# A two-layer hybrid decoder step: the odd layer's transposes in one pass, the gate rank's weight parts side by side

### Which function is being tuned?

```python
def gla_chunked(q, k, v, gk, s0):
    ...
    b = jnp.cumsum(gk, axis=2)
    b_last = b[:, :, -1:]
    qd = q * jnp.exp(b)
    kd = k * jnp.exp(-b)
    att = jnp.einsum('bnchd,bnjhd->bnhcj', qd, kd)
    att = jnp.where(jnp.tril(jnp.ones((C, C), dtype=bool)), att, 0.0)
    o_intra = jnp.einsum('bnhcj,bnjhe->bnche', att, v)
    delta = jnp.einsum('bnjhd,bnjhe->bnhde', k * jnp.exp(b_last - b), v)
    ...
    o_inter = jnp.einsum('bnchd,bnhde->bnche', qd, s_starts.swapaxes(0, 1))
    return (o_intra + o_inter).reshape(B, T, H, DV), s_final

def gla_mixer(zq, zk, zv, zg, zr, s0, w_alpha_up, b_alpha, out_gain, chunked):
    ...
    gk = jax.nn.log_sigmoid((zr @ w_alpha_up + b_alpha).astype(jnp.float32)) / GLA_TAU
    fn = gla_chunked if chunked else gla_recurrent
    o, s = fn(q, k, v, gk, s0.astype(jnp.float32))
    o = rms_norm(o, out_gain).reshape(B, T, GLA_WIDTH).astype(zv.dtype) * jax.nn.silu(zg)

def mixer_even(...):
    z = h @ w_in
    q = rope(rms_norm(zq.reshape(B, T, A_HEADS, HEAD_DIM), q_gain), pos)
    k = rope(rms_norm(zk.reshape(B, T, A_KV_HEADS, HEAD_DIM), k_gain), pos)
    attn = swa_prompt(q, k, v, sinks)        # swa_sample for the 8 decode tokens
    conv_y, new_conv = short_conv(zc * zh, conv_prev, conv_w)
    y = jnp.concatenate([attn, zb * conv_y], axis=-1) @ w_out

def mixer_odd(...):
    z = h @ w_in
    zq, zk, zv, zg, zr, zp = jnp.split(z, [o1, o2, o3, o4, o5], axis=-1)
    oc, new_s = gla_mixer(zq, zk, zv, zg, zr, gla_s0, w_alpha_up, b_alpha, gla_gain, is_prompt)
    od, new_pool = pool_mix(zp, pool_prev, pool_prev_valid, w_pool, pool_scale)
    y = jnp.concatenate([oc, od], axis=-1) @ w_out

def run_trunk(...):      # DEPTH 2: layer 0 is even, layer 1 is odd
    x = x + y
    x = x + swiglu(rms_norm(x, prm['norm_ffn'][layer]), w_gate[layer], w_up[layer], w_down[layer])
```

### What does the change do?

The gate rank's unit is now rounded and subtracted for its 16 columns alone, and the high and low parts lie side by side in one tile of 32 columns. The same matmul with `xh` gives both products and one with `xl` is added, in groups of two; `zr` and `wup` have 32 rows, with `w_alpha_up` loaded twice, so that the next product adds the two halves. `k2_T` and `v_T` make all 128-column transposes first and then the 8-column ones, these too as transposes. `gla_out` makes its seven products in the order within, within, before, before, before, within, within. `out_T` uses transposes by the identity; VectorE multiplies the attention output and `dS` by the norm factor in place, at steps 57 and 58, and the diagonal tiles go. The two calls of `out_T` stand behind units 60 and 64 (were 59 and 63), with what follows them moved along. In the even layer the rotation of each group is done in two steps of the loop, with looser waits of TensorE, and parts of the first half's convolution come one or two units later.

```diff
...
         attS = put("attS", [P, 8, CH], after("kdiag"))
-        zr = put("zr", [16, T], after("attS"))
+        zr = put("zr", [32, T], after("attS"))
         qz = put("qz", [P, GH, NB * 2 * NB], after("zr"))
...
         assert after("pst") <= end_a, (after("pst"), end_a)
-        dgo = put("dgo", [P, 2 * GH, P], after("ext"))
-        assert after("dgo") <= after("vf")
         oT = [z.rearrange("p c t -> p (c t)")[:, 2 * GDV * (h % 2):2 * GDV * (h % 2 + 1)]
...
         dS = put("dS", [CH + 2 * NB, GDV], reg_b)
-        dgd = small[:, 16:32]
         osum, oroot, ovar = small[:, 32:41], small[:, 42:51], small[:, 52:61]
...
         dmix = put("dmix", [P, 2, T], after("tree"))
-        wup = put("wup", [16, 512], after("dmix"))
+        wup = put("wup", [32, 512], after("dmix"))
         sqj = put("sqj", [P, GDV], after("wup"))
...
 
+        def is_rank(n):
+
+            return n in (U_ODD + ODD_FIRST[1], U_ODD + ODD_FIRST[1] + 1)
+
+        def by_rank(buf, n):
+
+            return buf[:, n % RING, :].rearrange("p (k n) -> p k n", k=8)
+
         def beyond(n, i, step):
...
                 act.wait_ge(units_done, free)
+            if is_rank(n):
+                act.activation(by_rank(whi, n)[:, :, 0:16], by_rank(raw, n)[:, :, 0:16], ACT.Copy).then_inc(hi_done, 1)
+                return
             for k, (dst, src) in enumerate(zip(pieces(whi, n, True), pieces(raw, n))):
...
             dve.wait_ge(hi_done, at_turn(dve, i, step, n + 1))
+            if is_rank(n):
+                w = by_rank(whi, n)
+                dve.tensor_tensor(w[:, :, 16:32], by_rank(raw, n)[:, :, 0:16], w[:, :, 0:16].bitcast(F32), ALU.subtract).then_inc(lo_done, 1)
+                return
             for dst, src, hi in zip(pieces(wlo, n, True), pieces(raw, n), pieces(whi, n, True)):
...
                 if q:
-                    pe.wait_ge(qk_ready, q)
+                    pe.wait_ge(rot_read, q)
                 for t in range(n):
...
             def kv_T():
-                pe.wait_ge(qk_ready, 3)
+                pe.wait_ge(rot_read, 3)
                 pe.wait_ge(evac_g, G_EVEN + 3)
...
                 pe.wait_ge(kv_tok, 1)
+                pe.wait_ge(qk_ready, 3)
                 if i:
...
                 pe.wait_ge(evac_g, G_ODD + 2)
-                pe.wait_ge(d_odd, 16)
+                pe.wait_ge(d_odd, 32)
                 for h in range(GH):
...
                 pe.wait_ge(k2_ok, 1)
+                for q in range(2):
+                    for h in range(GH):
+                        pe.transpose(ps[:, 5 + q, h * P:(h + 1) * P], ubuf[:, h, q * P:(q + 1) * P], ident)
                 for h in range(GH):
-                    cs = slice(h * P, (h + 1) * P)
-                    for q in range(2):
-                        pe.transpose(ps[:, 5 + q, cs], ubuf[:, h, q * P:(q + 1) * P], ident)
-                    mm = pe.matmul(ps[0:NB, 7, cs], kg[:, h, TP:T], ident, start=True, stop=True)
+                    mm = pe.transpose(ps[0:NB, 7, h * P:(h + 1) * P], kg[:, h, TP:T], ident)
                 mm.then_inc(k2t_ps, 1)
...
                 pe.wait_ge(lo3_ok, 1)
+                for q in range(2):
+                    for t in range(4):
+                        pe.transpose(ps[:, 5 + q, t * P:(t + 1) * P], vf[:, t, q * P:(q + 1) * P], ident)
                 for t in range(4):
-                    cs = slice(t * P, (t + 1) * P)
-                    for q in range(2):
-                        pe.transpose(ps[:, 5 + q, cs], vf[:, t, q * P:(q + 1) * P], ident)
-                    mm = pe.matmul(ps[0:NB, 7, cs], vf[:, t, TP:T], ident, start=True, stop=True)
+                    mm = pe.transpose(ps[0:NB, 7, t * P:(t + 1) * P], vf[:, t, TP:T], ident)
                 mm.then_inc(vt_ps, 1)
...
                     pe.wait_ge(lo3_ok, h // 2 + 2)
-                for q in range(2):
-                    for first in (True, False):
-                        for p in range(2):
-                            n, r = 2 * q + p, CH * p
-                            out = ps[r:r + CH, 7 if h % 2 else 4, q * GDV:(q + 1) * GDV]
-                            if first:
-                                mm = pe.matmul(out, attS[r:r + CH, 2 * h + q, :], vtok[r:r + CH, q, h * GDV:(h + 1) * GDV],
-                                               start=True, stop=n == 0)
-                            elif n:
-                                mm = pe.matmul(out, qg[:, h, n * CH:(n + 1) * CH], st[:, h % 2, n - 1, :], start=False, stop=True)
+                def out(n):
+                    r = CH * (n % 2)
+                    return ps[r:r + CH, 7 if h % 2 else 4, n // 2 * GDV:(n // 2 + 1) * GDV]
+
+                def within(n):
+                    r, q = CH * (n % 2), n // 2
+                    return pe.matmul(out(n), attS[r:r + CH, 2 * h + q, :], vtok[r:r + CH, q, h * GDV:(h + 1) * GDV],
+                                     start=n < 2, stop=n != 1)
+
+                def before(n):
+                    return pe.matmul(out(n), qg[:, h, n * CH:(n + 1) * CH], st[:, h % 2, n - 1, :], start=n > 1, stop=n == 1)
+
+                within(0)
+                within(1)
+                before(1)
+                before(2)
+                before(3)
+                within(2)
+                mm = within(3)
                 mm.then_inc(go_ps, 1)
...
 
+                pe.wait_ge(dg_ok, half + 1)
                 if half:
...
                 else:
-                    pe.wait_ge(dg_ok, 1)
                     pe.wait_ge(pml, 8)
...
                 for t in range(4):
+                    e, rows = t % 2, slice(CH * (t // 2), CH * (t // 2) + 2 * NB)
+                    at = TP - NB * half
+                    pe.transpose(ps[:, 4 + t, at:at + 2 * NB], dS[rows, e * P:(e + 1) * P], ident[rows, rows])
+                for t in range(4):
                     h, e = 2 * half + t // 2, t % 2
-                    hp, r = h // 2, CH * (h % 2)
                     for q in range(2):
-                        pe.matmul(ps[:, 4 + t, q * P:(q + 1) * P], oT[h][:, q * GDV + e * P:q * GDV + (e + 1) * P], dgo[:, 2 * h + q, :],
-                                  start=True, stop=True)
-                    mm = pe.matmul(ps[:, 4 + t, TP:T], dS[r:r + 2 * NB, e * P:(e + 1) * P], dgd[r:r + 2 * NB, NB * hp:NB * (hp + 1)],
-                                   start=True, stop=True)
+                        mm = pe.transpose(ps[:, 4 + t, q * P:(q + 1) * P], oT[h][:, q * GDV + e * P:q * GDV + (e + 1) * P], ident)
                 mm.then_inc(oss, 1)
...
                         pe.wait_ge(lo_done, n + 1)
-                        for k in range(8):
-                            for m, (w, r) in enumerate(((whi, xh), (whi, xl), (wlo, xh))):
-                                mm = pe.matmul(ps[0:80, 7, 0:T], w[:, n % RING, k * P:k * P + 80], r[8 * j + k],
-                                               start=j == k == m == 0, stop=j == 1 and k == 7 and m == 2)
+                        for k in range(0, 8, 2):
+                            for m, r in enumerate((xh, xl)):
+                                for kk in (k, k + 1):
+                                    mm = pe.matmul(ps[0:32, 7, 0:T], by_rank(whi, n)[:, kk, 0:32], r[8 * j + kk],
+                                                   start=j == kk == m == 0, stop=j == 1 and kk == 7 and m == 1)
                         mm.then_inc(units_done, 1)
...
                         dec_out(s - 41)
-                    if s in (59, 63):
-                        out_T((s - 59) // 4)
+                    if s in (60, 64):
+                        out_T((s - 60) // 4)
                     for half in range(2):
...
                 for h in range(2):
-                    if u == (52, 71)[h]:
+                    if u == (53, 71)[h]:
                         act.wait_ge(conv_y, h + 1)
...
             act.dma_start(pst[:, :, :], a["pool_state_T"]).then_inc(d_pst, 16)
-            act.dma_start(wup[:, :], a["w_alpha_up"][0]).then_inc(d_odd, 16)
+            for k in (0, 16):
+                act.dma_start(wup[k:k + 16, :], a["w_alpha_up"][0]).then_inc(d_odd, 16)
             gla_in = a["state_gla"][0].rearrange("b h k v -> k b h v")
...
                 for half in range(2):
-                    if s == (62, 65)[half]:
+                    if s == (63, 65)[half]:
                         act.wait_ge(oc_ok, half + 1)
...
                         conv_times(1)
-                    if u == (53, 71)[h]:
+                    if u == (54, 71)[h]:
                         dve.wait_ge(conv_h, h + 1)
...
                     if u == (14, 21, 29)[q]:
-                        cos = cst_e[:, C_COS - C_KEEP:C_COS - C_KEEP + T].unsqueeze(1).broadcast_to([P, n, T])
                         sin = cst_e[:, C_SIN - C_KEEP:C_SIN - C_KEEP + T].unsqueeze(1).broadcast_to([P, n, T])
...
                         dve.tensor_tensor(gbuf[:, 0:n, :], ps[:, qbank(q):qbank(q) + n, 0:T], sin, ALU.mult).then_inc(rot_read, 1)
+                    if u == (15, 22, 30)[q]:
```

(23 more changed lines are left out.)

### What does the profiler show before the change?

How to read it: one execution, slowest core, us unless ns; L and a number is a source line. 1 busy time by engine, 2 the same in 40 slices (tenths; PEclk the granted TensorE clock), 3 DMA queues, 4 the chain that set the end, 5 groups by cost and what they waited for, 6 DMA issues and landing times.

```text
span 2217.3 us, 43506 instructions
## 1 busy us (share of the span) xinstructions
PE 2209.5 (100%) x18158; PEld 2173.9 (98%) x18158; DVE 1215.6 (55%) x1307; ACT 950.9 (43%) x1073; POOL 17.1 (1%) x20
## 2 busy tenths in 40 slices
PE   9999999999999999999999999999999999999999
PEld 9999999999999999999998889999999999999999
DVE  7777656555555555444465565655555555554443
ACT  7545345344433443443353434554434344343332
POOL 0000000000000000000000020000000000000000
PEclk9999999999999999999999999999999999999999
DMA  6754465556555565555564574565555556556554
GB/s 236 245 168 150 137 181 182 187 167 195 179 186 182 170 193 184 183 177 186 188 195 153 170 247 153 174 192 176 189 182 183 184 171 191 184 183 191 191 192 132
DMA packets 218171, 405.11 MB, mean 183 GB/s; under 512 B 15521, under 2 KB 29473, under 8 KB 217905
## 3 DMA queue, kind: packets, MB, share of 16 engines
q1 hardware_dynamic: 201952, 385.22, 54.3%
q10 hardware_dynamic: 16112, 18.35, 2.6%
HBM read 395.67 MB, written 9.93 MB: 183 GB/s over the span
## 4 chain that ended last, share of the span: by engine, by line
PE 95%; DVE 2%; ACT 1%; DMA 1%; issue 0%; ACTq 0%; SPq 0%; DVEq 0%
PE ps L549 61%; PE ps L555 30%; DMA raw<-in_w_in_even 1%; DVE wlo L433 1%; ACT whi L424 1%; PE ps L889 0%; PE ps L879 0%; PE ps L628 0%; PE ps L924 0%; PE ps L646 0%; PE ps L905 0%; PE ps L850 0%; PE ps L853 0%; PE ps L833 0%; PE ps L685 0%
## 5 line engine op out<-in xcount | busy, mean ns | idle before, releaser
L433 DVE TENSOR_TENSOR wlo<-raw,whi 128x1024 fp32r<-128x1024 f32 (+1 forms) x746 | 884.8, 1201 | 807.0 <-ACT whi L424 805.6
L424 ACT ACTIVATE whi<-raw 128x1024 fp32r<-128x1024 f32 (+1 forms) x746 | 764.4, 1038 | 900.2 <-PE ps L555 868.8
L549 PE MATMUL ps<-xh,whi 128*128 128x264 f32 x3904 | 797.3, 285 | 1.2 <-ACT whi L424 0.6
L549 PE MATMUL ps<-xl,whi 128*128 128x264 f32 x3904 | 789.0, 283 | 0.0
L549 PEld LDWEIGHTS ps<-xh,whi 128*128 128x128 f32 x3904 | 601.8, 189 | 14.6 <-issue 10.6
L549 PEld LDWEIGHTS ps<-xl,whi 128*128 128x128 f32 x3904 | 600.9, 189 | 0.0
L555 PE MATMUL ps<-xh,wlo 128*128 128x264 f32 x3904 | 557.4, 283 | 0.0
L555 PEld LDWEIGHTS ps<-xh,wlo 128*128 128x128 f32 x3904 | 505.4, 188 | 0.0
L549 PE MATMUL ps<-hh,whi 128*128 128x264 f32 x1920 | 387.2, 283 | 0.0
L549 PE MATMUL ps<-hl,whi 128*128 128x264 f32 x1920 | 387.2, 283 | 0.0
L549 PEld LDWEIGHTS ps<-hh,whi 128*128 128x128 f32 x1920 | 294.6, 188 | 0.0
(11 more groups left out here) (229 smaller groups left out, 564.9 us busy)
## 6 DMA issues: line engine op xcount, KB each, us to landing
raw<-in_w_gate SPq DMA_DIRECT2D x176, 512.0 KB, 4.3
raw<-in_w_up SPq DMA_DIRECT2D x176, 512.0 KB, 4.5
raw<-in_w_down SPq DMA_DIRECT2D x176, 512.0 KB, 3.6
raw<-in_w_in_even SPq DMA_DIRECT2D x71, 512.0 KB, 4.3
raw<-in_w_in_odd SPq DMA_DIRECT2D x66, 512.0 KB, 3.8
raw<-in_w_out_odd SPq DMA_DIRECT2D x32, 512.0 KB, 4.1
raw<-in_w_out_even SPq DMA_DIRECT2D x16, 512.0 KB, 4.5
raw<-in_w_out_even SPq DMA_DIRECT2D x32, 256.0 KB, 4.2
```

The costliest lines, as they stand in the source:

```text
L424: ins = act.activation(dst, src, ACT.Copy)
L433: ins = dve.tensor_tensor(dst, src, hi.bitcast(F32), ALU.subtract)
L549: pe.matmul(ps[:, bank + t, 0:T], whi[:, s, c:c + P], r[k0 + kk], start=first and kk == 0 and m == 0, stop=False)
```

### How fast was the old version?

| what | before |
|---|---|
| median of 3 runs | 2220.61 us (2219.12 to 2222.93) |
| the profiled execution | 2219.41 us, span 2217.3 us |
| granted TensorE clock | 0.998 |
| TensorE matmul busy | 2209.5 us, 18158 instructions |
| VectorE busy | 1215.6 us, 1307 instructions |
| ScalarE busy | 950.9 us, 1073 instructions |
| DMA, mean over the span | 183 GB/s |
| chain that ended last | TensorE 95%, VectorE 2%, ScalarE 1%, DMA 1% |

### Faster or slower?

Faster: a run takes 0.59% less time than it did.

The changed kernel takes 2206.27 us (median of 4 runs, 2205.02 to 2206.90) against 2220.02 us of the kernel before (4 runs, 2219.12 to 2222.93). The ratio is 0.9941 with a 95% interval of 0.9929 to 0.9952, so the kernel is faster by 0.6%. The span of the profiled execution went from 2217.3 to 2202.9 us, 14.4 us less.

A forecast was written before the change was run, and what follows sets the result against it. The prediction took TensorE to bound the odd layer, so savings count one for one: 1.95 + 4.2 + 5.0 + 0.95 = 12.1 us, from 2220.6 to about 2208.5, likeliest 2209.0 us, range 2205.5 to 2212.5.

The forecast's parts named there:

- The gate rank's unit: Odd layer's gate rank: 48 matmuls at 0.122 us each become 32, saving 1.95 us.
- `k2_T` and `v_T`: Odd layer: twelve transposes 0.1 us apart plus 0.1 us for shape changes, 1.4 us saved three times, 4.2 us.
- `out_T`: Odd layer: each call falls from 3.8 to 1.3 us as twelve transposes, 2.5 us saved twice, 5.0 us.
- The wait of 0.95 us for the diagonal tiles: First `out_T` waited for VectorE's diagonal tiles; standing one unit later should remove the wait, 0.95 us.
- The new order in `gla_out`, the rotation and the convolution steps: Both layers' reordered steps: counted as zero, since TensorE showed no wait there that they could remove.
- The likeliest time: Whole kernel: 2209.0 us, a little above about 2208.5, as single small transposes may come further apart than 0.1 us.
- the reserve: Whole kernel: the step from about 2208.5 up to 2209.0 us, for small transposes possibly more than 0.1 us apart.
- The feared case: VectorE late: TensorE waits some 5 us at projection, as much for weight parts; about 2224 us; slower-by-over-0.2% chance 0.03.

### Why was the prediction right, and where it missed?

The kernel went from 2220.02 to 2206.27 us; forecast were 2209.0 us, with a range of 2205.5 to 2212.5, and a gain. The main cause is the one it named: TensorE is busy from end to end, and the change takes instructions, and changes of shape between them, out of its stream in the odd layer. By block, 1.94 us went at the gate rank, 4.35 us in the three transposes of keys and values, 5.39 us in the two transposes of the attention output, 0.95 us with a wait and 0.62 us in the four `gla_out`, 13.25 us together. Between the two norm sums that enclose the odd layer's mixer the trace fell from 341.64 to 328.33 us. With the even layer put back as it was and the odd layer left changed, the stretch was 328.31 us and the kernel took 2204.85 us, against 2218.90 us for the kernel before beside it.

Point by point:

- The gate rank's unit, 48 matmuls cut to 32. Forecast 1.95 us, measured 5.84 to 3.90, so 1.94. A matmul of 264 columns came every 0.122 us whether 80 or 32 weight columns were stored, so it is the number of matmuls that counts.
- `k2_T` and `v_T`, forecast 1.4 us each at a price of 0.1 us for each transpose, measured 2.68 to 1.23, so 1.45. The sum was right, but the grouping that the change makes in them is not what pays. With all transposes kept and their order mixed again, `k2_T` still took 1.23 us. The order matters while float32 matmuls that store 8 columns stand between the transposes: grouped, but with the narrow parts as float32 matmuls by the identity, it took 1.94 us, against 2.68 us mixed.
- `out_T`, forecast 2.5 us each, measured 2.75 and 2.64. The new block was sized at 1.3 us and took 1.07: eight transposes over 128 rows and four over 16 rows, which come 0.06 us apart. Here the order does pay: mixed, the same twelve transposes took 1.95 us.
- The wait of 0.95 us for the diagonal tiles, forecast to go since `out_T` stands one unit later, went, and VectorE's scalings in place brought no wait. They end at 1328.3 us and `out_T` starts at 1330.4; one unit earlier it would have waited some 0.8 us, an estimate.
- "The new order in `gla_out`, the rotation and the convolution steps" were counted as zero, since TensorE showed no wait there that they could remove. This step failed, in size and in reasoning. `gla_out` has no wait to lose, but it fell from 2.32 to 2.16 us in each of four calls, 0.62 us together, with the same seven products and one change of shape fewer: those within a chunk have 64 rows and 64 stored columns, those with the state before 128 rows and 64 columns, and the weight units around them 128 and 128. The Trainium skill, "TensorEngine Tiling (Array Packing)", section "Key Properties", says that changing the tiling mode, not just the tile, drains TensorE; this trace agrees in kind, at 0.16 us for one change here and 0.15 us for one in `out_T`. The even layer did have a wait in the kernel before, 1.4 us for the squares; it went, but the wait for `qk` grew from 0.4 to 1.3 us, and up to the first scores no clear gain is left: from the first norm sum it is 84.37 us before, 83.75 with the same even layer once more, and 83.89, 83.86 and 84.28 in three kernels with the changed one. The later convolution steps cost 0.8 us, by a new wait for `pT` (75.25 against 74.45 us).
- The likeliest time was put 0.5 us above the sum in case single small transposes came further apart than 0.1 us. They came 0.11 us apart over 128 rows (eight in 0.88 us), but the next unit's first matmul starts 0.03 us after the last of them, and those over 16 rows start 0.06 us apart. So the blocks, sized at 1.3 us, took 1.23 and 1.07 us, and the reserve had the wrong sign.

The ledger of the odd layer gives 13.25 us against the 12.1 forecast. The span fell by 14.4 us. The other 1.1 us lies in the even layer's mixer and is the clock's, which is luck as far as these runs show: TensorE ran at a granted clock of 0.50 (1.2 GHz) for 10.2 us there in the kernel before and for 6.8 us in the changed one, worth about 1.6 us, an estimate from matmuls that start 0.22 and 0.12 us apart. No run here shows that the change brings this about. At equal clock, 6.8 us at the lower level, the even layer as before was 0.8 us faster than the changed one. These two leave 0.3 us of the 1.1 open.

The feared case, VectorE coming late in both layers, did occur in small in the even layer, as the longer wait for `qk` and as ScalarE's 0.91 us behind the convolution, and not in the odd layer.

### What carries over to other kernels?

On a TensorE that never waits, price a block of small work by the distance from its first start to the next block's first start, and split that price in two: passes, and changes of shape (contracted rows and stored columns). A float32 matmul by the identity costs two passes, and where it stores few columns (8 here) a change at each end as well, so make it a transpose first. Among transposes grouping then pays only where the number of contracted rows changes (16 and 128 here); products that stay matmuls are grouped by rows and stored columns. A scaling that rides on such a matmul as a diagonal matrix is cheaper on an engine that has time, and a step moved to a later slot must be looked at on every engine that handles its result in program order. And before a difference of 1 or 2 us between two traces is put down to code, read the granted clock stretch by stretch: a mean of 0.998 in both hid 3.4 us at half the clock.

### What did the runs show of the hardware?

- A change between transposes over 16 rows and over 128 costs 0.15 us, one between products of different shapes in `gla_out` 0.16 us (64 rows by 64 stored columns, 128 by 64, and the unit's 128 by 128), and one between transposes over 128 rows with 128 and with 8 stored columns nothing (1.23 us in either order). Between transposes and float32 matmuls with 8 stored columns it is about 0.12 us (2.68 against 1.94 us for six changes more).
- This last price goes with the 8 stored columns and not with the change from transpose to matmul. A transpose (L675) followed by a float32 matmul with 128 stored columns (L676) stands in the even layer of the kernel before:

```profile
240.62 0.27 PE L675 MATMUL ps<-cst,pS 128*128 128x128 f32 x1
240.73 0.33 PE L676 MATMUL ps<-dg,cst 128*128 128x64 f32 x2
240.87 0.49 PE L549 MATMUL ps<-xh,whi 128*128 128x264 f32 x2
```

The matmul starts 0.11 us after the transpose, as one transpose after another does; with 8 stored columns it starts 0.20 us after, in all twelve such places of the kernel before. The first pair is 0.11 us apart in all five traces. The Trainium skill, "TensorEngine Tiling (Array Packing)", section "Restrictions", lists transpose mode for float32 among what column tiling excludes. This trace is in line with that: a transpose with 8 stored columns costs no change, and a matmul with 8 does.
- TensorE's granted clock can fall to half inside the small work of a mixer, with no wait of the engine. In the kernel before, timeline of TensorE behind `dec_scores`, 32 matmuls with 8 moving columns that end the full-clock stretch at 229.8 us:

```profile
230.35 0.64 PE L549 MATMUL ps<-xl,whi 128*128 128x264 f32 x2
230.79 0.64 PE L549 MATMUL ps<-xh,whi 128*128 128x264 f32 x2
```

With the even layer's code the same and the odd layer's changed:

```profile
229.77 0.40 PE L561 MATMUL ps<-xl,whi 128*128 128x264 f32 x2
230.01 0.40 PE L561 MATMUL ps<-xh,whi 128*128 128x264 f32 x2
```

The pairs start 0.44 us apart at a granted clock of 0.50 and 0.24 us apart at 1.00. The unit takes 4.5 us in the first, 4.3 in the changed kernel, where the clock falls 1.4 us later, and 3.0 in the three others, where it does not fall here. The 32 like matmuls of `dec_attend` took 3.49 us where the clock fell only behind them, and 3.90 to 4.24 us in the four traces where it fell before they ended; in all five it fell during them or within 1 us behind them. Whether the first fall goes with the program or with the single execution, one trace of each can't tell.
